# Gathers of 64 columns, two-pass fp32r row returns, and two split weight units in a mixture-of-experts backbone

### What does this kernel compute?

```python
logits = hf @ w_r + b_r
top_v, top_i = lax.top_k(logits, 2)                 # 2 of 8 experts for each of 256 tokens
gates = jax.nn.softmax(top_v, axis=-1)
combine = jnp.sum(jax.nn.one_hot(top_i, 8) * gates[..., None], axis=-2)
for e in range(8):                                  # w1, w3: 1024 x 2816; w2: 2816 x 1024
    out = out + combine[:, e:e+1] * ((silu(hf @ w1[e]) * (hf @ w3[e])) @ w2[e])
return rmsnorm(x + g2 * out, final_g)
```

### What does the change do?

Three things change. The gather writes 64 columns instead of 96 for the positions with 64 slots, and the gathered columns are stored per gather turn. For the first seven positions `scatter` takes the rows in two fp32r parts: ScalarE copies the scaled rows as fp32r (`rows_hi`), VectorE writes the difference (`rows_lo`), and the one-hot matmul runs once on each part in place of one fp32 matmul; position 7 keeps the fp32 matmul. Two of the 264 units are each fetched by two transfers, of partitions 0 to 119 and of 120 to 127.

```diff
+WHOLE = P - EIGHT_QUEUES          # 128 - 8
+ON_EIGHT_QUEUES = [Y_UNIT[10, 1], Y_UNIT[19, 1]]
...
+                if v % UNITS in ON_EIGHT_QUEUES:
+                    sp.dma_start(dst[0:WHOLE, :], src[0:WHOLE, :]).then_inc(unit_in[v % UNITS_HELD], 16)
+                    sp.dma_start(dst[WHOLE:P, :], src[WHOLE:P, :]).then_inc(unit_in[v % UNITS_HELD], 16)
+                else:
+                    sp.dma_start(dst, src).then_inc(unit_in[v % UNITS_HELD], 16)
...
-                cols = C * len(GATHERS[turn])
+                cols = slots_gathered(turn)
...
-                pe.wait_ge(yt_ready, before(e, r, 1, 2) + BLOCKS_OF[e] - 1)
-                    i = mm(banks[half][:, :], to_token[part, n, :], rows_01[part, :], start=True, stop=small)
+                if e < NE - 1:
+                    pe.wait_ge(y_rest, halves_before(e, r) + BLOCKS_OF[e] - 1)
+                    passes = [rows_hi, rows_lo]
+                else:
+                    pe.wait_ge(y_scaled, before(e, r, 1, 2) + BLOCKS_OF[e] - 1)
+                    passes = [[rows_01, rows_2]]
+                for x in passes:
+                    last = x is passes[-1]
+                    for half in range(2):
+                        part = slice(HD * half, HD * half + HD)
+                        i = mm(banks[half][:, :], by_token[part, n, :], x[0][part, :],
+                               start=(x is passes[0]), stop=(last and small))
...
+                    f(rows_hi[0], rows_01, ACT.Copy).then_inc(y_head, 1)
+                            i = f(rows_hi[1][part, :], rows_2[part, :], ACT.Copy)
...
+                tt(rows_lo[0], rows_01, rows_hi[0].bitcast(F32), ALU.subtract).then_inc(y_rest, 1)
+                        i = tt(rows_lo[1][part, :], rows_2[part, :], rows_hi[1].bitcast(F32)[part, :], ALU.subtract)
```

More of the change, by code:

```diff
@@ L72 @@
 BLOCK_ORDER = [[1, 0] if i in SMALL else [0, 1, 2] for i in range(NE)]
-PLACE = [3, 4, 5, 6, 1, 2, 3, 0]
 GATHERS = [(0,), (1,), (2, 3), (7, 4, 5, 6)]
+GATHER_ORDER = [3, 0, 1, 2]
 FILL_ROWS = [2, 2, 2, 1]
@@ L104, with slots_gathered, first_slot, gathered_at @@
 H_UNIT, Y_UNIT, UNITS = unit_numbers()
+EIGHT_QUEUES = 8
+WHOLE = P - EIGHT_QUEUES
+ON_EIGHT_QUEUES = [Y_UNIT[10, 1], Y_UNIT[19, 1]]
 def slots(i):
     return BLOCK * BLOCKS_OF[i]
+def slots_gathered(turn):
+    return sum(slots(e) for e in GATHERS[turn])
+def first_slot(turn, e):
+    return sum(slots(x) for x in GATHERS[turn][:GATHERS[turn].index(e)])
+def gathered_at(turn):
+    return KT * sum(slots_gathered(t) for t in GATHER_ORDER[:GATHER_ORDER.index(turn)])
 def before(i, r, small, large):
     each = [small if p in SMALL else large for p in range(NE)]
+    return r * sum(each) + sum(each[:i])
+def halves_before(i, r):
+    each = [BLOCKS_OF[p] - 1 for p in range(NE - 1)]
     return r * sum(each) + sum(each[:i])
@@ L222, in backbone @@
         held = nc.alloc_sbuf_tensor_at("gathered", [P, 3 * 2048], F32, offset=xT_base + 4 * 2048)
+        held_r = view("gathered_halves", 3 * 2048, xT_base, 2048)
         rows_01, rows_2 = scr[:, 4096:4608], scr[:, 4608:5120]
+        rows_lo = [scr_r[:, 4096:4608], scr_r[:, 4608:5120]]
+        rows_hi = [held_r[:, 5120:5632], held_r[:, 5632:6144]]
         act_01, act_2 = scr[:, 5120:5632], scr[0:2 * BLOCK, 5632:6144]
@@ L227, in backbone @@
         slots_turned = scr[:, 7680:8192]
-        to_token, to_token_2 = (slots_turned[:, a:a + 2 * P].rearrange("p (n t) -> p n t", n=2) for a in (0, 2 * P))
+        slots_turned_r = scr_r[:, 7680:8192]
+        to_token = [[x[:, a:a + 2 * P].rearrange("p (n t) -> p n t", n=2) for a in (0, 2 * P)]
+                    for x in (slots_turned_r, slots_turned)]
         sel_at = [[xT[:, n * TT + S:n * TT + S + C] for n in range(2)],
                   [xT[:, (2 + n) * TT + S:(2 + n) * TT + S + C] for n in range(2)]] + \
-                 [[xT[:, (2 + n) * TT:(2 + n) * TT + C * len(m)] for n in range(2)] for m in GATHERS[2:]]
+                 [[xT[:, (2 + n) * TT:(2 + n) * TT + slots_gathered(t)] for n in range(2)] for t in (2, 3)]
         sel_slots = [[xT[:, n * TT + z * P:n * TT + (z + 1) * P] for n in range(2)] for z in range(2)]
@@ L260, in gathered_block @@
         def gathered_block(e, k, b):
-            at = PLACE[e] * KT * C + k * C + b * BLOCK
+            turn = [e in m for m in GATHERS].index(True)
+            at = gathered_at(turn) + k * slots_gathered(turn) + first_slot(turn, e) + b * BLOCK
             return held[:, at:at + BLOCK]
@@ L323, in backbone @@
         a_silu, a_tok, a_mm, a_t01, a_t2 = (sem(n) for n in ["a_silu", "a_tok", "a_mm", "a_t01", "a_t2"])
-        y_shift, yt_ready, scatter_mm, scatter_added = (
-            sem(n) for n in ["y_shift", "yt_ready", "scatter_mm", "scatter_added"])
+        y_shift, y_scaled, y_head, y_rest, scatter_mm, scatter_added = (
+            sem(n) for n in ["y_shift", "y_scaled", "y_head", "y_rest", "scatter_mm", "scatter_added"])
         slot_sel, slot_mm, slot_ready = (sem(n) for n in ["slot_sel", "slot_mm", "slot_ready"])
@@ L439, in backbone, with unit_landed @@
         unit_base = [level[s] if s < SLOTS and third == 0 else 0 for s, third in RING_AT]
+        def unit_landed(v):
+            fills = range(v % UNITS_HELD, v + 1, UNITS_HELD)
+            return unit_base[v % UNITS_HELD] + 16 * sum(2 if x % UNITS in ON_EIGHT_QUEUES else 1 for x in fills)
         def filled_by(n):
@@ L640, in load @@
                     sp.wait_ge(*free_at.get(RING_AT[v], (mx_mm, 2 * IN_TILES)))
-                sp.dma_start(dst, src).then_inc(unit_in[v % UNITS_HELD], 16)
+                if v % UNITS in ON_EIGHT_QUEUES:
[3 more added lines that the diff above has]
+                    sp.dma_start(dst, src).then_inc(unit_in[v % UNITS_HELD], 16)
             def expert_weights(r):
@@ L1168, in landed_unit @@
             def landed_unit(v):
-                pe.wait_ge(unit_in[v % UNITS_HELD], unit_base[v % UNITS_HELD] + 16 * (v // UNITS_HELD + 1))
+                pe.wait_ge(unit_in[v % UNITS_HELD], unit_landed(v))
             def gather(r, turn, i_, ps):
                 pe.wait_ge(sel_ready, SELECTS * r + turn + 1)
-                cols = C * len(GATHERS[turn])
+                cols = slots_gathered(turn)
                 for c in range(FILL_ROWS[turn]):
@@ L1182, in gather @@
                                 i = mm(ps[32 * q:32 * q + 32, c * cols:(c + 1) * cols],
-                                       h2_rows[:, n, k * P + 32 * q:k * P + 32 * q + 32], sel_at[turn][n],
+                                       h2_rows[:, n, k * P + 32 * q:k * P + 32 * q + 32], sel_at[turn][n][:, 0:cols],
                                        start=(n == 0), stop=(n == 1))
@@ L1209, in scatter @@
                 pe.wait_ge(slot_ready, NE * r + e + 1)
-                pe.wait_ge(yt_ready, before(e, r, 1, 2) + BLOCKS_OF[e] - 1)
                 small = e in SMALL
-                for half in range(2):
-                    part = slice(HD * half, HD * half + HD)
-                    i = mm(banks[half][:, :], to_token[part, n, :], rows_01[part, :], start=True, stop=small)
-                    if small:
-                        i.then_inc(scatter_mm, 1)
-                if not small:
[L1218 to L1221, removed]
+                if e < NE - 1:
[4 more added lines that the diff above has]
+                    passes = [[rows_01, rows_2]]
+                by_token, by_token_2 = to_token[e == NE - 1]
+                for x in passes:
[4 more added lines that the diff above has]
+                               start=(x is passes[0]), stop=(last and small))
+                        if last and small:
+                            i.then_inc(scatter_mm, 1)
+                if not small:
+                    for x in passes:
+                        last = x is passes[-1]
+                        for half in range(2):
+                            part = slice(HD * half, HD * half + BLOCK)
+                            i = mm(banks[half][:, :], by_token_2[part, n, :], x[1][part, :], start=False, stop=last)
+                            if last:
+                                i.then_inc(scatter_mm, 1)
             def second_unit(r, g, u):
@@ L1232, in second_unit @@
                     if j == 0 and NE * r + e:
-                        pe.wait_ge(yt_ready, before(e, r, 1, 2))
+                        pe.wait_ge(y_scaled, before(e, r, 1, 2))
                 landed_unit(v)
@@ L1737, in gathered_rows @@
                     act.wait_ge(gather_mm, fill_of(turn, i_ + 1, r))
-                    m, ks = len(GATHERS[turn]), FILL_ROWS[turn]
-                    at = PLACE[GATHERS[turn][0]] * KT * C
-                    to = held[:, at:at + m * KT * C].rearrange("p (b k t) -> p k b t", b=m, k=KT)
+                    cols, ks = slots_gathered(turn), FILL_ROWS[turn]
                     for c in range(ks):
                         k = ks * i_ + c
-                        i = f(to[:, k, :, :], ps[:, c * m * C:(c + 1) * m * C].rearrange("p (b t) -> p b t", b=m),
```

(40 more changed lines are left out.)

### Where does the old version spend its time?

The page is one execution under the profiler, slowest core; times in us unless marked ns, Lnnn a source line. Parts: engine busy times, 40 slices in busy tenths (PEclk is TensorE's granted clock), DMA queues, the critical chain, the costliest instruction groups (busy, mean ns, idle before and its releaser), DMA issues.

```text
span 1450.3 us, 25986 instructions
## 1 busy us (share of the span) xinstructions
PE 1393.8 (96%) x11407; PEld 825.9 (57%) x11407; DVE 538.9 (37%) x980; ACT 405.4 (28%) x713; POOL 0.2 (0%) x4
## 2 busy tenths in 40 slices
PE   6999889999999999999889999999999999999897
PEld 3788557888888888878768333333323333333332
DVE  3699884522322323378975102111020111101122
ACT  4423485522222322366583111100101101000011
POOL 0000000000000000000000000000000000000000
PEclk9999999999999999999999999999999999999999
DMA  9989903531330142421328999999999999999996
GB/s 351 384 312 340 358 2 117 175 115 60 117 115 30 59 174 87 137 96 59 133 103 312 403 359 406 410 410 409 412 411 410 411 410 410 410 412 411 409 412 244
DMA packets 134744, 391.47 MB, mean 270 GB/s; under 512 B 7104, under 2 KB 38368, under 8 KB 124384
## 3 DMA queue, kind: packets, MB, share of 16 engines
q1 hardware_dynamic: 133792, 388.85, 69.8%
q10 hardware_dynamic: 832, 0.88, 0.2%
HBM read 388.66 MB, written 1.05 MB: 269 GB/s over the span
## 4 chain that ended last, share of the span: by engine, by line
PE 88%; DVE 6%; DMA 3%; ACT 1%; SPq 1%; issue 1%; DVEq 0%; ACTq 0%
PE bank L1285 27%; PE bank L1243 11%; PE bank L1106 5%; PE bank L1108 5%; PE bank L1107 5%; PE bank L812 4%; PE bank L813 4%; PE bank L814 4%; DMA weight_ring<-in_w_ada 3%; PE bank L1115 3%; PE bank L1117 3%; PE bank L1116 3%; PE bank L1251 3%; PE bank L756 2%; DVE weight_ring L1989 2%; PE bank L1187 1%
## 5 line engine op out<-in xcount | busy, mean ns | idle before, releaser
L1285 PE MATMUL bank<-weight_ring,gathered 128*32 128x512 f32 (+1 forms) x3656 | 392.9, 560 | 4.7 <-issue 4.7
L1285 PEld LDWEIGHTS bank<-weight_ring,gathered 128*32 128x32 f32 x3656 | 121.5, 110 | 237.1 <-issue 236.0
L1243 PE MATMUL bank<-weight_ring,scratch 128*32 128x512 f32 x1248 | 146.4, 593 | 0.0
L2360 DVE TENSOR_TENSOR scratch<-scratch,bank 64x512 f32<-64x512 f32 (+1 forms) x60 | 38.4, 639 | 255.0 <-ACT scratch L1757 252.9
L1108 PE MATMUL bank<-slot_halves,slot_halves 128*128 128x512 f32 x336 | 130.7, 389 | 0.0
L1107 PE MATMUL bank<-hT_halves,slot_halves 128*128 128x512 f32 x336 | 130.7, 389 | 0.0
L1106 PE MATMUL bank<-slot_halves 128*128 128x512 f32 x320 | 124.6, 389 | 0.0
L1989 DVE SCALAR_TENSOR_TENSOR weight_ring<-scratch,conv_weights,weight_ring 128x512 f32<-128x512 f32 (+1 forms) x207 | 121.1, 635 | 2.2 <-ACT weight_ring L1546 0.3
L813 PE MATMUL bank<-hT_halves,slot_halves 128*128 128x512 f32 (+1 forms) x336 | 114.8, 342 | 0.0
L812 PE MATMUL bank<-slot_halves,slot_halves 128*128 128x512 f32 (+1 forms) x268 | 98.5, 367 | 1.1 <-DVE hT_halves L1871 1.1
L1757 ACT ACTIVATE scratch<-bank 64x512 f32<-64x512 f32 (+1 forms) x60 | 33.4, 556 | 229.6 <-PE bank L1285 228.7
(11 more groups left out here) (310 smaller groups left out, 1741.2 us busy)
## 6 DMA issues: line engine op xcount, KB each, us to landing
weight_ring<-in_exp_w SPq DMA_DIRECT2D x203, 1024.0 KB, 15.6
weight_ring<-in_w_ada SPq DMA_DIRECT2D x24, 2048.0 KB, 14.1
weight_ring<-in_exp_w SPq DMA_DIRECT2D x62, 768.0 KB, 14.8
weight_ring<-in_ffn_w SPq DMA_DIRECT2D x33, 1024.0 KB, 5.4
extra_unit<-in_exp_w SPq DMA_DIRECT2D x13, 1024.0 KB, 16.0
weight_ring<-in_w_out SPq DMA_DIRECT2D x4, 2048.0 KB, 10.9
weight_ring<-in_w_in SPq DMA_DIRECT2D x6, 1024.0 KB, 7.9
weight_ring<-in_w_in SPq DMA_DIRECT2D x2, 3072.0 KB, 17.3
```

The lines of the kernel that those rows point to most:

```text
L1243: i = mm(bank[6][quarter, :], at01[:, c0:c0 + BLOCK], w2[:, i_, half * 512:(half + 1) * 512], start=(first and i_ == 0), stop=(last and i_ ...
L1285: i = mm(ps[BLOCK * job:BLOCK * (job + 1), 0:cw], gathered_block(e, k, b), w[:, kk, a * cw:(a + 1) * cw], start=(k == 0), stop=(k == KT - 1))
```

### How fast was the old version?

| what | value |
|---|---|
| median time of 3 runs | 1457.82 us (1457.02 to 1458.68) |
| the profiled execution's own time | 1452.4 us |
| its span | 1450.3 us |
| TensorE busy, share of the span | 1393.8 us, 96% |
| expert phase with DMA at 410 GB/s or so | about 900 to 1425 us |
| landing of a 1 MB unit after its issue, median | 12.2 us at 850 to 950, 20.5 us at 1350 to 1450 |
| only wait of PE's weight loads put down to a transfer, after 1428 | 0.67 us, until 1436.88 |
| last matmul of the last unit ends | 1438.89 us |
| start to start of fp32r matmuls 128x512 at 600 us (128 rows) | 0.22 to 0.23 us |
| PE idle from 1355.52, put down to "issue" | 4.46 us |

### What was predicted before the run?

The prediction took the weight transfers at 410 GB/s to bound the end, so TensorE's savings mostly become waiting; 1.5 us from the tail plus 0.5 us from earlier refills gave about 2 us: 1455.6 us, between 1451.5 and 1459.5 us.

### Did it help?

Slower: a run takes 0.84% more time than it did.

The changed kernel takes 1468.82 us (median of 5 runs, 1466.18 to 1474.15) against 1457.02 us for the kernel before (5 runs; its first three are those of the table above): the ratio is 1.0084, with a 95% interval of 1.0068 to 1.0100. It is some 12 us slower. The profiled execution took 1466.18 us, its span is 1463.4 us.

What follows compares the result with a forecast made beforehand.

Steps and rivals of the forecast that it cites:

- What set the end: Expert phase: weight transfers at 410 to 411 GB/s; last units land around 1437 us, then about 11 us of unchanged work.
- less work on TensorE: Expert phase: about 15 us less work; TensorE would reach the last units earlier and wait, so little reaches the end.
- 1.5 us of gain in the tail of the transfers: Last transfers: the two split units probably relieve one engine by 5 us; others finish close behind, so 1.5 us counted.
- the bytes stay the same: Weight transfers: full from 900 us, before the first return runs, with bytes unchanged by the change.
- the fading rate at the end: Transfer tail: from 1427 us only some 60% of 410 GB/s, as if some engines were done, dying away 1434 to 1437 us.
- an earlier start of the refills: Weight transfers: refills starting earlier were to give 0.5 us.
- The sum for TensorE: Expert phase: shorter gathers and two-pass returns together take about 15 us of work off TensorE.
- The shorter gathers: Later gathers on TensorE: two large ones shrink by a sixth, about 3.1 us; the small one by about 0.6 us.
- should halve each one: Returns of seven positions, some 23 us: two fp32r passes keep the record number and halve each record, saving roughly 12 us.
- The rival that the prediction named: Near the end: waiting TensorE drops to its lower clock, last unit and return run slow, ending at 1460 us; slower 0.15.

### Why was the prediction wrong?

**What set the end was read rightly.** The prediction said that the weight transfers, at 410 GB/s without a break, hold the end, and that less work on TensorE would only turn into waiting. With the two split units put back to one transfer each, and the shorter gathers and two-pass returns kept, the kernel took 1455.83 us, a ratio of 0.9996 (0.9979 to 1.0012) to the kernel before. TensorE waited 9.5 us for weight units in that run.

**The main cause of the slowdown is the two split units, and the prediction had their sign wrong.** It said that a split takes work from one DMA engine, and counted 1.5 us of gain in the tail of the transfers. It held that the bytes stay the same, and so took the rate as given too. The bytes did stay the same, but the split cost about 12 us. For about 12 us around 1080 us and 20 us around 1340 us the rate fell from 410 GB/s to between 219 and 361 GB/s, with all engines busy: 4.3 and 7.2 us of transfer lost, and some 0.6 us more after the second dip, on the one path that sets the end. The last unit came 13 us later. The kernel before with nothing but the two splits took 1468.44 us (ratio 1.0080), the changed kernel 1468.82 us (1.0084). No rival in the prediction had a split that slows the transfers; the one way to a slower kernel that it named was TensorE's clock.

**Which property of the split does it.** Split by columns, so that both transfers still span 128 partitions, the two units cost nothing that the runs resolve (1456.92 us, ratio 0.9999). Split into 112 and 16 partitions they cost as much as 120 and 8 (1471.30 us, ratio 1.0106). So it is neither the second transfer nor an engine that is left out, but transfers that span part of the partitions, queued among transfers of all 128.

A mechanism that fits is that in a transfer of 128 partitions each DMA engine writes partitions of its own, and in a shorter one it writes others' too, so that two engines meet at one entrance to the memory and both slow down; packets of whole units slowed as well, from 314 to 532 ns for 8 KB. The trace does not say which engine writes which partition, nor whether the slow side is the reading of the weights or the writing, so this is argued and not shown. The Trainium skill, in "DMA: Bandwidth & Descriptors", section "Why a DMA increments its semaphore by 16 and not by 1", has a transfer run on the largest number of engines up to 16 that divides its slowest dimension, which is 15 for 120 partitions and 16 for 112. The trace agrees: a whole unit lands in 16 parts, a unit split at 120 and 8 landed in 23 (15 and 8), one split at 112 and 16 in 32. As both splits were equally slow here, that number alone does not explain the cost. The Trainium skill, in "DMA: Bandwidth & Descriptors", section "The descriptor swizzle", gives each engine one port's partitions in a transfer of 128; the split by columns, which keeps all 128 partitions and cost nothing, is in line with that.

**Why nothing came back in the tail.** The prediction read the fading rate at the end as some late engines close together, and still counted 1.5 us from relieving one of them. The trace of the kernel before shows that it is not one engine. A unit lands in 16 parts, and the time from the first to the last grows steadily: 2.4 us at 916 us, 4.2 us at 1086 us, 9.9 us at the last unit. There eight parts land within 5.2 us and the other eight from 8.0 to 9.9 us. Taking 5 us from one of eight late parts leaves the other seven. Nor was it a late one that gained, as far as the trace tells: after the first split one part landed 1.8 us ahead of all others (0.1 us with the splits put back). The last unit's parts landed over 10.7 us with the splits and 11.0 us with them put back. The 0.5 us that the prediction added for an earlier start of the refills is more than these runs resolve.

**The sum for TensorE was too large, without effect on the time.** The shorter gathers saved about what was said: 2.6 us of 18.6 us in the two larger ones, against 3.1 us forecast, and 0.9 us in the small one, against 0.6 us. But "should halve each one" failed for the returns. By the starts of their matmuls, eight records went from 2.12 to 1.33 us and the returns of the seven positions from 23.3 to 14.7 us: 8.6 us saved and not 12. The two halves of a return's rows start together in both kernels; from one such pair to the next it takes 0.53 us in fp32 and 0.33 us in fp32r, where a half would be 0.27 us. In all TensorE lost about 12 us of work, not 15.

**The rival that the prediction named came in part, and away from the end.** It feared that TensorE, waiting, would drop to its lower clock near the end, so that the last unit and the return run slow and the kernel ends at 1460 us. With the splits put back and the shorter gathers and returns kept, TensorE waited 3.3 us for one unit, and its granted clock then fell to half (1.2 in place of 2.4 GHz) for 3.4 us from 1289 us on. The 48 matmuls there took 6.75 us; the same work at full clock took 5.15 us (start, us, what):

```profile
1289.79 6.75 PE bank L1336 x48
...
1322.75 5.15 PE bank L1336 x48
```

The window has it too, with the granted clock, the DMA share and the rate as its last three columns:

```profile
1289.30:1292.60 3.30, 2.81 (x16) 0.92 (x20) 0.00 (x0) 0.00 (x0) 0.00 (x0) 0.50 1.02 407
```

The kernel before has no such fall there. It cost the end nothing, as the transfers set it: that run took 1455.83 us. From 1425 to 1440 us the granted clock was 1.00 in the kernel before, in the changed kernel and in the one with the splits put back, and the last return's eight records took 1.99 us in each.

**What stays open.** What sets the length of a dip is not settled. With two earlier units split, issued at 898 and 930 us, each dip lost 4.6 to 4.7 us and the kernel took 1467.74 us (ratio 1.0076); the units just ahead of these dips landed over 4.2 and 6.8 us. In the changed kernel the dips lost 4.3 and 7.2 us or more, behind units that landed over 4.7 and 10.0 us. So the dearest dip came with the widest spread of landings, but between 4.2 and 6.8 us the spread made no difference, and neither a fixed price nor one that grows with the spread is shown. Whether the 120 or the 8 partitions do the harm was not tried alone.

### What carries over to other kernels?

Where transfers run at their full rate and set the end, first ask of each part of a change whether it touches the transfers: some 12 us less work on another engine can be worth nothing, and 0.7% of the units fetched in another shape can cost 0.8% of the time. (The trace counts 280 units, 264 MB in all; 264 is the number of MB, not of units.) A DMA share near 1 says that engines hold packets, not that bytes move; look at GB/s beside it. Try a new shape of transfer alone, at full load, ahead of any sum about it.

### What did the runs show of the hardware?

Two units among 280, each split into transfers of 120 and 8 or of 112 and 16 partitions, lowered the rate of everything queued around them: from 410 GB/s to lows of 187 to 275 GB/s, in dips of 10 to 20 us, though a unit of 1 MB moves in about 2.5 us at the full rate. Splitting by columns did not.

Under one queue at 410 GB/s the 16 parts of equal transfers drifted apart by about 7.5 us in 520 us (from 2.4 us at 916 us to 9.9 us at 1437 us), and in the end they stood in two groups of eight. What makes them drift is not shown.
